# FFN down by column halves, with seven instead of eight block products for 8 of its 44 pairs of feature blocks

## The diff under test

FFN down now goes over all 44 chunks for the left column half and then over all 44 for the right one. Its unit is a pair of chunks (two weight tiles); `q` counts pairs, 22 in a half (`PAIRS`), 44 in all. All loops of the stage are written out. The tiles' numbers follow: tile `T_DOWN + 2 * q + e`.

In each half four pairs (5, 9, 13 and 17, `ROW_SUMS`) are done as a product of two by two blocks with seven products (Winograd's form of Strassen's scheme): the blocks are the two token blocks by the two chunks, and the two chunks by the two 512-column blocks. That is 21 matmuls instead of 24. Such a pair needs four sums of hidden blocks (GpSimd, during FFN up, from `hidT` into `s_raw`) and four sums of weight blocks (VectorE, `weight_sums`), and each is split into high and low as well. Four of the seven products are gathered in the four PSUM banks that the half's own result does not use, and are added to the result once in a half by VectorE (`fold`), at pair 20 (left) and 40 (right). During those pairs, and during the last two, TensorE does one token block over two pairs, then the other.

The splitting of the hidden features is divided: the high part is made on ScalarE (`pair_high`), in the order of the weight tiles, and the low part on GpSimd (`pair_low`). Only pairs 0 and 1 are still split by GpSimd alone. The copy `hidden_staged` is gone. The left half's squares and gains are done in the middle of the right half.

Around it several semaphores of earlier stages are merged (`masks_made` with `dt_placed`, `bias_out` with `bias_in`, the first layer's roots with the later ones, `eps_added` into a chain on VectorE), with the same order of work. The four `raw` slots lie in one tensor, and buffers of FFN down lie where those of FFN up were.

```diff
+PAIRS = FC // 2
+DOWN_PAIRS = 2 * PAIRS
+ROW_SUMS = 5, 9, 13, 17
+FOLD_AT = PAIRS - 2, 2 * PAIRS - 4
+FINAL_AT = 2 * PAIRS - 2
...
-            with sp.Fori(0, FC // 4) as i:
-                for j in range(8):
-                    load(T_DOWN + j, rows_of[:, bass.ds(i, 1), j % 4, j // 4, :], (1, TILE), i, 8)
+            for half in range(2):
+                with sp.Fori(0, FC // 4) as i:
+                    for j in range(4):
+                        load(T_DOWN + half * FC + j, rows_of[:, bass.ds(i, 1), j, half, :], (1, TILE), i, 4)
...
         @block.tensor
+            def seven_products(q):
...
+                pe.wait_ge(ff["split"], split_count(q))
+                ready(tile)
+                triple(banks[sums[0]], high[:, 0, 0:P], low[:, 0, 0:P], whi(tile)[:, mine], wlo(tile)[:, mine],
+                       first).then_inc(tiles_used, 1)
+                ready(tile + 1)
+                triple(result(0, 0), high[:, 1, 0:P], low[:, 1, 0:P], whi(tile + 1)[:, mine], wlo(tile + 1)[:, mine], False)
+                triple(result(0, 1), s_high[b][:, 3, :], s_low[b][:, 3, :], whi(tile + 1)[:, 512:], wlo(tile + 1)[:, 512:],
+                       False).then_inc(tiles_used, 1)
+                pe.wait_ge(ff["t_low"], 2 * s + 1)
+                with_t(banks[sums[1]], 0, s_high[b][:, 0, :], s_low[b][:, 0, :], first)
+                with_t(banks[sums[3]], 1, s_high[b][:, 2, :], s_low[b][:, 2, :], first)
+                pe.wait_ge(ff["t_low"], 2 * s + 2)
+                with_t(banks[sums[2]], 2, s_high[b][:, 1, :], s_low[b][:, 1, :], first)
+                with_t(result(1, 0), 3, high[:, 1, P:], low[:, 1, P:], False).then_inc(ff["sevens_done"], 1)
+            def fold_products(q, half):
+                for n in range(4):
+                    last = down_rows(q + n // 2, n % 2, 1)
                 last.then_inc(ff["first_rows"], 1)
+                pe.wait_ge(ff["folded"], 3 * half + 1)
+                for n in range(4):
+                    down_rows(q + n // 2, n % 2, 0).then_inc(tiles_used, 1)
...
         @block.scalar
+            def pair_high(q):
+                if q < PAIRS:
+                    act.wait_ge(ff["hidden"], UP_GROUPS if seven(q) else q + 1)
+                    act.wait_ge(ff["split"], 2 + len(ROW_SUMS))
+                if not seven(q):
+                    act.wait_ge(tiles_used, T_DOWN + 2 * EIGHTS[EIGHTS.index(q) - 2] + 2)
+                    nc.scalar.copy(high_and_low(q)[0], hidden_pair(q)).then_inc(ff["high"], 1)
+                    return
+                s = SEVENS.index(q)
+                wait(act, ff["sevens_done"], s - 1)
+                nc.scalar.copy(high_and_low(q)[0], hidden_pair(q))
+                nc.scalar.copy(s_high[s % 2], s_raw[:, ROW_SUMS.index(q % PAIRS), :, :]).then_inc(ff["high"], 1)
+            def sums_high(s):
+                act.wait_ge(ff["t_sums"], s + 1)
+                wait(act, ff["sevens_done"], s)
+                for j in (0, 2):
+                    nc.scalar.copy(t_high[:, j:j + 2, :], t_raw[:, j:j + 2, :]).then_inc(ff["t_high"], 1)
+            for n in range(LEAD, 2 * DOWN_PAIRS):
+                down_high(n)
...
+                if n % 2 == 1 and n // 2 >= 2:
+                    pair_high(n // 2)
+                    if seven(n // 2):
+                        sums_high(SEVENS.index(n // 2))
...
         @block.vector
+            def weight_sums(q):
...
+                done(v.tensor_tensor(t_raw[:, 0:2, :], b[:, 1::2, :], b[:, 0:2, :], ALU.subtract))
+                done(v.tensor_tensor(t_raw[:, 2, :], b[:, 3, :], t_raw[:, 0, :], ALU.subtract))
+                v.tensor_tensor(t_raw[:, 3, :], b[:, 2, :], t_raw[:, 2, :], ALU.subtract).then_inc(ff["t_sums"], 1)
+            def sums_low(s):
+                for j in range(2):
+                    dve.wait_ge(ff["t_high"], 2 * s + j + 1)
+                    at = slice(2 * j, 2 * j + 2)
+                    v.tensor_tensor(t_low[:, at, :], t_raw[:, at, :], t_high[:, at, :].bitcast(F32),
+                                    ALU.subtract).then_inc(ff["t_low"], 1)
+            for n in range(LEAD, 2 * DOWN_PAIRS):
+                if n % 2 == 0 and seven(n // 2):
+                    weight_sums(n // 2)
+                down_low(n)
...
+                if n % 2 == 1 and seven(n // 2):
+                    sums_low(SEVENS.index(n // 2))
+                for half in range(2):
+                    if n == 2 * FOLD_AT[half] + 3:
+                        fold(half)
...
         @block.gpsimd
+            def row_sums(n, q):
+                pool.wait_ge(ff["hidden"], q + 1)
...
+                chain.done(g_.tensor_tensor(to[:, 0, :], a21, a22, ALU.add))
+                chain.done(g_.tensor_tensor(to[:, 1, :], to[:, 0, :], a11, ALU.subtract))
+                chain.done(g_.tensor_tensor(to[:, 2, :], a11, a21, ALU.subtract))
+                g_.tensor_tensor(to[:, 3, :], a12, to[:, 1, :], ALU.subtract).then_inc(ff["split"], 1)
+            def pair_low(q):
+                pool.wait_ge(ff["high"], q - 1)
+                high, low = high_and_low(q)
+                last = g_.tensor_tensor(low, hidden_pair(q), high.bitcast(F32), ALU.subtract)
+                if seven(q):
+                    b = SEVENS.index(q) % 2
+                    last = g_.tensor_tensor(s_low[b], s_raw[:, ROW_SUMS.index(q % PAIRS), :, :], s_high[b].bitcast(F32), ALU.subtract)
+                last.then_inc(ff["split"], 1)
...
             pool.dma_start(gbc[:, :], a["ln_ffn_post"].to_broadcast([P, D])).then_inc(gain_in, 16)
...
+            for n, q in enumerate(ROW_SUMS):
+                row_sums(n, q)
+            for q in range(2, DOWN_PAIRS):
+                pair_low(q)
```

More of the change, by code:

```diff
@@ L224, in program @@
     with ctx:
-        raw = [sb(f"raw{s}", [P, TILE]) for s in range(SLOTS)]
+        raw_slots = sb("raw", [P, SLOTS * TILE])
+        raw = [raw_slots[:, s * TILE:(s + 1) * TILE] for s in range(SLOTS)]
         w_high = [sb(f"w_high{s}", [P, TILE + LINE], F32R) for s in range(SLOTS)]
@@ L1236, in _, with eight_products @@
-            down_step(0)
-            with pe.Fori(1, FC // 4 - 1) as i:
-                down_step(i)
-            last_down_step(FC // 4 - 1)
+                    last = triple(banks[result_bank(half, t, k)], high[:, e, rows], low[:, e, rows],
+                                  whi(tile)[:, w], wlo(tile)[:, w], q % PAIRS == 0 and e == 0)
+                return last
+            def eight_products(q):
+                for e in range(2):
+                    down_rows(q, e, 0)
+                    down_rows(q, e, 1).then_inc(tiles_used, 1)
@@ new lines, in seven_products, with result, with_t @@
+            def seven_products(q):
+                half, s, tile = q // PAIRS, SEVENS.index(q), T_DOWN + 2 * q
+                first = s in (0, SEVENS_BY[0])
+                high, low = high_and_low(q)
+                sums, mine = sum_banks(half), slice(0, 512)
+                b = s % 2
+                def result(t, k):
+                    return banks[result_bank(half, t, k)]
+                def with_t(to, j, a_high, a_low, start):
+                    return triple(to, a_high, a_low, t_high[:, j, :], t_low[:, j, :], start)
+                pe.wait_ge(ff["split"], split_count(q))
+                ready(tile)
+                triple(banks[sums[0]], high[:, 0, 0:P], low[:, 0, 0:P], whi(tile)[:, mine], wlo(tile)[:, mine],
[10 more added lines that the diff above has]
+                with_t(result(1, 0), 3, high[:, 1, P:], low[:, 1, P:], False).then_inc(ff["sevens_done"], 1)
@@ L2598, in _, with down_low @@
             chain.leave(UP_GROUPS // 2 - 1)
-            for j in range(8):
-                split(T_DOWN + j)
-                if j == 0:
+            def down_low(n):
+                tile = T_DOWN + n
+                s = tile % SLOTS
+                dve.wait_ge(high_made, tile + 1)
+                width = 512 if n % 2 == 0 and seven(n // 2) else TILE
+                v.tensor_tensor(wlo(tile)[:, 0:width], raw[s][:, 0:width], whi(tile)[:, 0:width].bitcast(F32),
+                                ALU.subtract).then_inc(low_made, 1)
```

283 lines of the change are left out of this document (171 added, 112 removed).

## What the kernel has to compute

```python
h = rms_norm(x, ln_ffn_pre[l])
u = causal_depthwise_conv(h @ w_ffn_up[l], ffn_conv_w[l], ffn_conv_b[l])
gate, up = jnp.split(u, [FFN_HIDDEN], axis=-1)
f = (jax.nn.gelu(gate, approximate=True) * up) @ w_ffn_down[l]   # [256, 5632] @ [5632, 2048]
x = x + rms_norm(f, ln_ffn_post[l])
```

## The kernel as it stood

| | us |
|---|---|
| median of 3 runs | 1793.91 |
| lowest, highest | 1793.52, 1794.58 |
| the profiled execution: its time | 1794.22 |
| the profiled execution: its span | 1792.4 |

### Profiler output for the unedited kernel

The page is one execution under the profiler, slowest core; times in us unless marked ns, Lnnn a source line. Parts: engine busy times, 40 slices in busy tenths (PEclk is TensorE's granted clock), DMA queues, the critical chain, the costliest instruction groups (busy, mean ns, idle before and its releaser), DMA issues.

```text
span 1792.4 us, 34692 instructions
## 1 busy us (share of the span) xinstructions
PE 1774.3 (99%) x12924; PEld 1646.9 (92%) x12924; DVE 1152.9 (64%) x1832; ACT 909.3 (51%) x1366; POOL 149.9 (8%) x183
## 2 busy tenths in 40 slices
PE   8999999999999999999999999999999999999998
PEld 7999998899999789999998889999999999988886
DVE  7666665657777766776667666766666666644445
ACT  6666654554555555564445455545454444433333
POOL 0110110000110101000000000100000000133221
PEclk9999999999999999999999999999999999999999
DMA  9655555565454465676666646666666666666654
GB/s 316 180 155 159 149 163 183 176 189 176 153 153 142 153 198 172 179 205 180 176 176 190 197 132 196 192 192 197 195 214 195 195 198 194 189 196 191 196 192 138
DMA packets 245042, 328.10 MB, mean 183 GB/s; under 512 B 14568, under 2 KB 178576, under 8 KB 244448
## 3 DMA queue, kind: packets, MB, share of 16 engines
q1 hardware_dynamic: 243312, 320.23, 58.2%
q0 software_dynamic: 1648, 6.72, 1.3%
HBM read 324.78 MB, written 2.13 MB: 182 GB/s over the span
## 4 chain that ended last, share of the span: by engine, by line
PE 93%; DVE 2%; ACT 2%; issue 1%; DMA 1%; DVEq 0%; SPq 0%; POOL 0%; ACTq 0%; POOLq 0%
PE bank L567 17%; PE bank L568 17%; PE bank L569 17%; PE bank L575 7%; PE bank L576 7%; PE bank L577 7%; PE bank L1217 3%; PE bank L1216 3%; PE bank L1215 3%; PE bank L602 2%; PE scores L602 2%; PE bank L605 1%; PE scores L1217 1%; PE scores L1216 1%; PE scores L1215 1%
## 5 line engine op out<-in xcount | busy, mean ns | idle before, releaser
L1795 DVE TENSOR_TENSOR w_low<-raw,w_high 128x1024 fp32r<-128x1024 f32 x600 | 731.5, 1229 | 535.2 <-ACT w_high L1261 533.8
L1261 ACT CAST w_high<-raw 128x1024 fp32r<-128x1024 f32 x600 | 623.7, 1048 | 634.5 <-PE bank L569 346.2
L567 PE MATMUL bank<-hT_high,w_high 128*128 128x256 f32 x2720 | 760.6, 280 | 0.7 <-DVE hT_low L1803 0.3
L568 PE MATMUL bank<-hT_low,w_high 128*128 128x256 f32 x2720 | 754.1, 277 | 0.0
L569 PE MATMUL bank<-hT_high,w_low 128*128 128x256 f32 x2720 | 754.0, 277 | 0.0
L567 PEld LDWEIGHTS bank<-hT_high,w_high 128*128 128x128 f32 x2720 | 511.5, 188 | 8.4 <-issue 7.6
L568 PEld LDWEIGHTS bank<-hT_low,w_high 128*128 128x128 f32 x2720 | 510.8, 188 | 0.1
L569 PEld LDWEIGHTS bank<-hT_high,w_low 128*128 128x128 f32 x2720 | 510.9, 188 | 0.0
L575 PE MATMUL bank<-w_high,yT_high 128*128 128x512 f32 x384 | 152.3, 396 | 0.4 <-POOL yT_low L2664 0.4
L577 PE MATMUL bank<-w_high,yT_low 128*128 128x512 f32 x384 | 149.8, 390 | 0.0
L576 PE MATMUL bank<-w_low,yT_high 128*128 128x512 f32 x384 | 149.8, 390 | 0.0
(11 more groups left out here) (350 smaller groups left out, 2066.3 us busy)
## 6 DMA issues: line engine op xcount, KB each, us to landing
raw<-in_w_up SPq DMA_DIRECT2D x176, 512.0 KB, 4.5
raw<-in_w_in SPq DMA_DIRECT2D x88, 512.0 KB, 3.8
raw<-in_w_down SPq DMA_DIRECT2D x88, 512.0 KB, 4.6
raw<-in_w_swa SPq DMA_DIRECT2D x72, 512.0 KB, 3.9
raw<-in_w_c SPq DMA_DIRECT2D x47, 512.0 KB, 4.3
raw<-in_w_mlao SPq DMA_DIRECT2D x32, 512.0 KB, 3.8
raw<-in_w_swao SPq DMA_DIRECT2D x32, 512.0 KB, 4.6
raw<-in_w_out SPq DMA_DIRECT2D x32, 512.0 KB, 4.3
```

The lines of the kernel that those rows point to most:

```text
L567: nc.tensor.matmul(to, h, act_h[:, chunk, :], start=first, stop=False, skip_group_check=True)
L568: nc.tensor.matmul(to, h, act_l[:, chunk, :], start=False, stop=False, skip_group_check=True)
L1261: nc.scalar.copy(whi(tile, i, n), raw[s][:, :]).then_inc(high_made, 1)
L1795: v.tensor_tensor(wlo(tile, i, n), raw[s][:, :], whi(tile, i, n).bitcast(F32), ALU.subtract).then_inc(low_made, 1)
```

## Forecast, written ahead of the run

TensorE's matmuls were taken to bound FFN down: -5.44 us for 24 fewer, +4.9 for waits at eight seven-product pairs, +3.3 at the turns, in sum +2.7, giving 1796.7 on the median; range 1790 to 1806.5.

## Measured

About level: a run takes 0.34% more time than it did.

The changed kernel takes 1800.88 us (median of 6 runs, 1800.30 to 1802.42), the one before 1794.20 beside it (6 runs, 1793.52 to 1794.72): a ratio of 1.0034, 95% interval 1.0023 to 1.0045. It is slower by 6.7 us, which is more than the 0.2% that a measurement here can tell from no change. The forecast was 1796.7, in a range of 1790.0 to 1806.5.

The account below looks back on a forecast made before the run.

Parts of the forecast that it names:

- the likeliest case: The forecast itself, 1796.7 us, chance 62%; with 0.3 us either way in the lead, 1793.5 to 1800.
- What bounds the stage, and what a matmul is worth: FFN down lasts as long as its matmuls, 0.2267 us each; 24 fewer save 5.44 us if nobody is late.
- The order at a seven-product pair: Counted from pair q-2's last matmul end: GpSimd's first difference, VectorE's first `sums_low`, GpSimd's second; TensorE starts at 5.89, due 5.28.
- The size of that term: TensorE's wait at the first matmul of each seven-product pair: 0.61 us, eight times, 4.9 us.
- It is there at -3.9, in time: Second raw tile for a seven-product pair's weight sums: ordered at -8.5, landing 4.6 us later, before VectorE needs it.
- The turns: One token block over two pairs shortens the lead: 1.10 us lost at pairs 21, 22 and 42, 3.3 together.
- The folds hidden: Five `fold` operations, 3.4 to 3.8 us, hidden beside 24 matmuls (5.44); uncovered, 3.8 us, twice.
- Edits at nothing: Row sums in FFN up, load order, merged semaphores, written-out loops, tail and left-half squares: no cost taken.
- Both in a row: Rival, 10%: GpSimd does both differences consecutively, no loss in the eight pairs; -2.1 us, 1791.8.
- they do not meet: Rival, 12%: GpSimd always finds VectorE done; 1.7 us lost at turns, none in the eight pairs; 1790.2.
- VectorE keeps its turn: Rival, 16%: VectorE's second `sums_low` precedes GpSimd's second difference; TensorE 1.76 us late eight times, 1805.9.
- GpSimd going at 4.6: Seven-product pair: waiting GpSimd makes its second difference before VectorE's ready second `sums_low`, supported by a power's row at 57.38.

Follow-up runs that it names:

- fold divided: All low parts on VectorE with early turns, but pairs 2 and 3 on GpSimd and the left fold's sums one tile earlier; 1788.42 us, ratio 0.9967.
- early turns: Changed kernel with high parts of seven-product pairs and preparation of pairs 21, 22, 42 and 43 one pair earlier, in idle buffers; 1791.20 us, ratio 0.9973.
- low parts on VectorE: Changed kernel with both differences of each seven-product pair made by VectorE ahead of its weight-sum differences, lead unchanged; 1796.90 us, ratio 1.0013.
- the best one: The kernel whose left fold's sums come one tile earlier, with ten seven-product pairs instead of eight (1026 matmuls); 1787.94 us, ratio 0.9964.
- the doubled difference: Changed kernel with GpSimd's second difference of each seven-product pair made twice, GpSimd waiting for its first result before the repeat; 1822.51 us, ratio 1.0145.

## Review

### Why the prediction was right, and where it was mis-sized

The time lies in the range, and at the eight pairs and the turns the mechanism was the forecast one. But it is 0.9 us above the likeliest case's own upper end of 1800, and of the three outcomes "same" had the highest chance (47%); "slower", which came, had 41%. Step by step:

- **What bounds the stage, and what a matmul is worth.** Right: 1032 matmuls at 0.227. With no waits left, the stage took 234.44 us, 5.30 below before, of 5.44 forecast. In the changed kernel the usual step rose from 0.2269 to 0.2273, 0.4 us in the stage, which the prediction names as a sign of being wrong; without waits it is 0.2269 again (fold divided), so it goes with the waits, and why is not shown.
- **The order at a seven-product pair.** Right: the rows of pair 9 show VectorE's first `sums_low` between GpSimd's two differences and its second behind them. Counting from the same zero (1594.52 due, less 5.28: 1589.24), GpSimd was to end at 3.56 and 5.79, and TensorE to start at 5.89. It was 3.55, 5.78 and 5.83.
- **The size of that term.** Mis-sized: forecast 4.9, measured 6.6 with the steps behind. Of this 0.82 us is the step behind each restart, 0.08 to 0.11 long, which no row of before could show. Pair 5 adds 0.8, and what failed there is the start of VectorE's chain, "from -3.03 (the end of its `w_low` of tile 2q-1)". VectorE, GpSimd and TensorE at pair 5:

```profile
1562.62 0.68 DVE L2712 TENSOR_TENSOR hidden_T<-gate_gelu,up_conv 128x512 f32<-128x512 f32 x1
1563.22 1.22 DVE L2746 TENSOR_TENSOR w_low<-raw,w_high 128x1024 fp32r<-128x1024 f32 x1
1565.42 1.25 DVE L2757 TENSOR_TENSOR weight_sums<-raw 128x1024 f32<-128x1024 f32 x1 [0.98 <-DMA raw<-in_w_down]
...
1568.05 1.82 DVE L2746 TENSOR_TENSOR w_low<-raw,w_high 128x512 fp32r<-128x512 f32 x2
...
1563.00 2.59 POOL L2978 TENSOR_TENSOR hidden_low<-hidden_T,hidden_high 128x512 fp32r<-128x512 f32 x1 [4.15 <-ACT hidden_high L1865]
1568.96 2.06 POOL L2978 TENSOR_TENSOR sevens_high_low<-hidden_T,sevens_high_low 128x512 fp32r<-128x512 f32 x1 [3.37 <-ACT row_sums_high_low L1870]
1570.98 2.25 POOL L2981 TENSOR_TENSOR row_sums_high_low<-row_sums,row_sums_high_low 128x512 fp32r<-128x512 f32 x1
...
1573.33 0.47 PE L1256 MATMUL bank<-w_high,sevens_high_low 128*128 128x512 f32 x1 [1.20 <-issue]
```

  Here zero is 1566.69. That `w_low` ended at 1564.44, which is -2.25, since the end of FFN up (`hidden_T`) stood in front of it on VectorE. GpSimd's difference of pair 4 ended 1.15 behind it and the first `weight_sums` 1.08 behind that, at 1566.67; from there the chain is the one of pair 9, 0.8 late. The 0.98 for the raw tile cost nothing here: the tile was there at 1565.42, GpSimd let go at 1565.59.

  "It is there at -3.9, in time" was wrong as well. `weight_sums` stood waiting for the raw tile at six of the eight pairs (4.8 us in all, longest 1.2). At four of them it ended where GpSimd's difference put it anyway, 1.08 behind; at pair 17 it came 0.2 later for the tile, and TensorE with it:

```profile
1630.98 1.23 DVE L2757 TENSOR_TENSOR weight_sums<-raw 128x1024 f32<-128x1024 f32 x1 [1.23 <-DMA raw<-in_w_down]
```

  At pair 27, also 0.2 above the others, GpSimd ended in time (5.80) and TensorE started 0.25 behind it; TensorE has two more semaphores to wait for there (`sq` and `scaled`), but no run tries them.
- **The turns.** Right: 3.13 us at pairs 21, 22 and 42 (3.44 with the steps behind) for 3.3, and none at 41 and 43. Without the sums, 41 waited as well, as the argument from the pair ahead of it says.
- **The folds hidden.** Wrong at both; it cost 1.09 us at the second. I had counted five operations of 0.68 as starting with the other token block's 24 matmuls. In VectorE's order they stand behind `w_low` of the turn's last tile, 2.41 after zero by the prediction's own chain, and 2.41 + 3.6 is 6.0 for 5.28: some 0.7 late, whatever stands ahead. That the first fold cost nothing was luck. Pair 21's wait of 1.03 stands inside its turn and covers it; with early turns that wait is gone, and the first fold's 0.69 appears. At the second, VectorE was behind as well:

```profile
1762.18 6.81 DVE L2746 TENSOR_TENSOR w_low<-raw,w_high 128x1024 fp32r<-128x1024 f32 x4
1768.92 0.68 DVE L2775 COPY nx<-bank 128x512 f32<-128x512 f32 x1
...
1771.81 0.70 DVE L2779 TENSOR_TENSOR bank<-bank,nx 128x512 f32<-128x512 f32 x1
...
1762.56 1.98 POOL L2978 TENSOR_TENSOR hidden_low<-hidden_T,hidden_high 128x512 fp32r<-128x512 f32 x1 [1.38 <-ACT hidden_high L1865]
1765.32 1.46 POOL L2978 TENSOR_TENSOR hidden_low<-hidden_T,hidden_high 128x512 fp32r<-128x512 f32 x1 [0.77 <-ACT hidden_high L1865]
...
1772.56 0.50 PE L1256 MATMUL bank<-w_high,hidden_high 128*128 128x512 f32 x1 [0.82 <-DVE bank L2779]
```

  Four `w_low` stand back to back in 6.81 us, where four alone take 4.63 (low parts on VectorE), since GpSimd's two differences went between. Pair 39 is a seven-product one, next to the fold: its 4.5 us of work and the fold's were each counted as hidden, in the same slack.
- **Edits at nothing.** Right: row sums in FFN up, the loops and the semaphores (FFN down starts at 1544.56 in both, to the digit by luck, as other profiles of the same FFN up differ from it by up to 1.2 us; and the run without seven-product pairs leaves at most 0.1 us for the rest). The tail is 0.3 us longer; its last stores landed later.
- **The rivals.** "Both in a row" and "they do not meet" are out by the rows of pair 9. "VectorE keeps its turn" did not happen in any seven-product pair, but the experiment with low parts on VectorE shows that it can. The third instruction's price in that rival is wrong by its own numbers: 6.94 + 1.15 + 0.10 - 5.28 is 2.9 us a pair, not 4, and some 1815, not 1824.
- **Readings of rows.** The largest waits of FFN down are GpSimd's (`hidden_staged`, 238.8 and 136.0 us in total), not VectorE's 120.8; nothing rests on that. The row for GpSimd going at 4.6 does not bear it: behind the power's start VectorE's next `w_low` took its usual 1.22 us while the power is shown until 59.29, so there the two are shown at once, and nobody is seen to give way. That the choice came true was luck, as far as that row goes.

```profile
58.71 1.22 DVE L1795 TENSOR_TENSOR w_low<-raw,w_high 128x1024 fp32r<-128x1024 f32 x1
```

The Trainium skill ("SBUF — State Buffer", section "Who interferes with whom") has the two engines shut each other out for whole instructions, by order of issue. The lengths here agree (1.15 behind the other's end, 1.08 the other way round). On the order the runs do not: in the row at 1762.56 GpSimd waited for one `w_low`, and at 1575.09, in the like situation, for four. Why is open; I made no run for it.

### What to carry to other kernels

A matmul saved is worth its time only if the preparation of its unit keeps its lead, so write down for each unit when its inputs can start, which engine each step queues on and what stands in front of it there, and let neighbouring units draw on the same slack only once. One wait can cover another: mend the first, and the next appears, as at the first fold. A lead can cost nothing where a buffer is idle one unit sooner: of the 12.7 us of stage time between the changed kernel (245.82) and the best one (233.08), earlier preparation in idle buffers alone gave 9.1 (to 236.71). Where two engines take turns, count what the second of them costs the first: VectorE did more instructions in less time once GpSimd had stopped.

### What the runs showed of the hardware that was not expected

- **Clock.** With the doubled difference, TensorE stood idle 3.48 us ahead of 1575.32, and the eight steps behind took 0.42 to 0.47 us each, so the rest of the granted 0.57 of that stretch is the lower level, 1.2 GHz. Behind an idle time of 2.81 us (to 1708.12) two steps of 0.31 and then seven of 0.43 followed; behind 2.61 us, six times, none did, and the stretch from 1600.80 has 1.00. Either of the two slow places cost some 1.7 us beyond the wait itself (what the steps are longer than 0.227). The changed kernel's waits, 1.2 at most, left the clock at 1.00.
- **A restart's second step.** Behind nearly every wait the next step is 0.08 to 0.12 us longer as well, for waits from 0.25 to 2.8 us.
- **Turns.** The order of GpSimd and VectorE is not fixed: alternating in most places, three instructions of VectorE passing GpSimd in one (1575.09, low parts on VectorE).
